# A transformer layer on eight cores: x turned plain and modulated in place, first modulation sums shared by TensorE and VectorE, last quarter of the modulation rows summed in the attention

## The edit

Four things are changed together.

- The pieces of x are turned in another order, all features of the first half of the tokens first, and ScalarE copies them out of PSUM without modulation (`turned`). The modulation is done in place on `hT` afterwards, on VectorE for the first block of features of each stage (both blocks in stage 0) and on ScalarE for the second block of stages 1 to 3. The turning no longer waits for a modulation sum.
- In stage 0, four of the eight products of the modulation sum are done by TensorE as matmuls with a moving side one column wide (`first_mods_pe`), and the other four by VectorE.
- The squares, and the scaling by the inverse root, are split between ScalarE and VectorE (squares: two tiles of the first half and one of the second on ScalarE, five on VectorE; scaling: one tile of each half on ScalarE, three on VectorE). A square root on a constant stands ahead of them on ScalarE. `w_first` is loaded in four quarters, between the halves of the modulation weights.
- Of the 32 units of the rows, the last 8 are loaded once the recurrence has got to its last chunk, into other slots, and summed one after each head's `t` part of the attention on VectorE. The first 24 stay beside the projections.

```diff
     add("mods1", [[(0, w_mod[s])] for s in range(STAGES)])
-    add("first", [[(0, w_first)]])
     add("aq", whole(w_in, AQ, 2 * HALF))
...
 
-        hx_pieces = [(kc, hf) for kc in range(KC) for hf in range(2)]
+        hx_pieces = [(kc, hf) for hf in range(2) for kc in range(KC)]
         STAGE_KC = KC // STAGES
-        STAGE_PIECES = 2 * STAGE_KC
+        SQUARES_ACT = ((0, 1), (4,))
 
...
         def xnorm_act(act):
+            squared = 0
+
+            def turned(j0, j1):
+                for j in range(j0, j1):
+                    kc, hf = hx_pieces[j]
+                    act.wait_ge(hx_mm, j + 1)
+                    act.activation(hT[:, kc, hf * HALF:(hf + 1) * HALF], hx_bank(j), ACT.Copy).then_inc(hx_act, 1)
+
+            act.wait_ge(pool_const, 1)
+            act.activation(st[:, 7, 0:1], eps[:, 0:1], ACT.Sqrt)
             for hf in range(2):
                 act.wait_ge(x_in[hf], 16)
-                for t in range(4 * hf, 4 * hf + 4):
-                    if t:
-                        act.wait_ge(sq_done, t)
+                for t in SQUARES_ACT[hf]:
+                    if squared:
+                        act.wait_ge(sq_done, squared)
                     act.activation(njunk, xbuf[:, t, :], ACT.Square, accum_out=st[:, 0, t:t + 1]).then_inc(sq_done, 1)
+                    squared += 1
+                if hf:
+                    turned(0, 4)
                 act.wait_ge(ms_done, hf + 1)
...
                 act.activation(st[:, 2, o], st[:, 1, o], ACT.Sqrt).then_inc(rt_done, 1)
-            act.wait_ge(xn_ready, 1)
-            for t in range(4, 8):
+                if hf:
+                    turned(4, 6)
+                act.wait_ge(xn_ready, hf + 1)
+                t = 4 * hf + 3
                 act.activation(xbuf[:, t, :], xbuf[:, t, :], ACT.Copy, scale=st[:, 5, t:t + 1]).then_inc(xn_act, 1)
-            for j, (kc, hf) in enumerate(hx_pieces):
-                act.wait_ge(hx_mm, j + 1)
-                act.wait_ge(mods_done, 2 * (kc // STAGE_KC) + 2)
-                act.activation(hT[:, kc, hf * HALF:(hf + 1) * HALF], hx_bank(j), ACT.Identity,
-                               bias=mods[:, 1, kc:kc + 1], scale=mods[:, 0, kc:kc + 1]).then_inc(hx_act, 1)
+            turned(6, len(hx_pieces))
+            for s in range(1, STAGES):
+                modulate_act(act, s)
 
...
         def xnorm_dve(dve, step):
+            squared = 0
             for hf in range(2):
                 o = slice(4 * hf, 4 * hf + 4)
-                dve.wait_ge(sq_done, 4 * (hf + 1))
+                dve.wait_ge(x_in[hf], 16)
+                for t in range(4 * hf, 4 * hf + 4):
+                    if t not in SQUARES_ACT[hf]:
+                        step(dve.tensor_tensor_reduce(out=relu[0], in0=xbuf[:, t, :], in1=xbuf[:, t, :], scale=1.0,
+                                                      scalar=0.0, op0=ALU.mult, op1=ALU.add, accum_out=st[:, 0, t:t + 1]))
+                squared += len(SQUARES_ACT[hf])
+                dve.wait_ge(sq_done, squared)
                 dve.tensor_scalar(st[:, 1, o], st[:, 0, o], 1.0 / D, EPS, ALU.mult, ALU.add).then_inc(ms_done, 1)
...
                 rsqrt_dve(dve, step, o)
-                if hf == 0:
-                    for t in range(4):
-                        dve.tensor_scalar(xbuf[:, t, :], xbuf[:, t, :], st[:, 5, t:t + 1], None,
-                                          ALU.mult).then_inc(xn_done, 1)
-                else:
-
-                    dve.sem_inc(xn_ready, 1)
+                dve.sem_inc(xn_ready, 1)
+                for t in range(4 * hf, 4 * hf + 3):
+                    dve.tensor_scalar(xbuf[:, t, :], xbuf[:, t, :], st[:, 5, t:t + 1], None, ALU.mult).then_inc(xn_done, 1)
+
+        def modulate_dve(dve, kc):
+
+            dve.wait_ge(hx_act, KC + kc + 1)
+            dve.wait_ge(mods_done, 2 * (kc // STAGE_KC) + 2)
+            dve.tensor_scalar(hT[:, kc, :], hT[:, kc, :], mods[:, 0, kc:kc + 1], mods[:, 1, kc:kc + 1], ALU.mult, ALU.add
+                              ).then_inc(h_mod, 1)
+
+        def modulate_act(act, s):
+
+            kc = STAGE_KC * s + 1
+            act.wait_ge(hx_act, 2 * KC + s - 1)
+            act.wait_ge(mods_done, 2 * s + 2)
+            act.activation(hT[:, kc, :], hT[:, kc, :], ACT.Identity, bias=mods[:, 1, kc:kc + 1],
+                           scale=mods[:, 0, kc:kc + 1]).then_inc(hx_act, 1)
 
...
 
-            dve.wait_ge(hx_act, 2 * KC)
+            dve.wait_ge(h_mod, STAGES + 1)
+            dve.wait_ge(hx_act, 2 * KC + STAGES - 1)
             dve.wait_ge(first_mm, 4)
...
             kc, hf = hx_pieces[j]
-            pe.wait_ge(xn_act if hf else xn_done, 4)
+            pe.wait_ge(xn_done, 3 * (hf + 1))
+            pe.wait_ge(xn_act, hf + 1)
             if j >= 2:
...
         def first_pe(pe):
-            w = wslots[slot_of[seg0["first"]]]
-
             def tokens(kc, t):
-                return pe.matmul(first_bank(t), hT[:, kc, t * P:(t + 1) * P], w[:, kc, 2 * P:FIRST_W],
+                return pe.matmul(first_bank(t), hT[:, kc, t * P:(t + 1) * P], first_w[:, kc, 2 * P:FIRST_W],
                                  start=False, stop=(kc == KC - 1 and t % 2 == 1))
...
                 for f in range(2):
-                    ins = pe.matmul(bank(4)[:, f * P:(f + 1) * P], w[:, kc, f * P:(f + 1) * P], hT[:, kc, O0:S],
+                    ins = pe.matmul(bank(4)[:, f * P:(f + 1) * P], first_w[:, kc, f * P:(f + 1) * P], hT[:, kc, O0:S],
                                     start=False, stop=(kc == KC - 1 and f == 1))
...
 
-            for i in range(5):
+            for i in (0, 1, 2, 3, 4, 7):
                 pe.matmul(bank(i), premask[:, 0, :], premask[:, 0:4, :].rearrange("p t n -> p (t n)"), start=True,
                           stop=False)
-            xnorm_pe(pe, 0)
-            xnorm_pe(pe, 1)
+            for j in range(KC):
+                xnorm_pe(pe, j)
+            first_mods_pe(pe)
+            turned = KC
+            for j in range(2):
+                xnorm_pe(pe, turned)
+                turned += 1
+            mods_pe(pe, 0)
             for s in range(STAGES):
-                mods_pe(pe, s)
+                pe.wait_ge(m_in[s], 32)
+                kcs = range(STAGE_KC * s, STAGE_KC * (s + 1))
+                for kc in kcs:
+                    if s and kc == kcs[-1]:
+                        pe.wait_ge(hx_act, 2 * KC + s)
+                    else:
+                        pe.wait_ge(h_mod, s + 2 if s else kc + 1)
+                    for hf in range(2):
+                        if 0 < s < STAGES - 1 and (kc, hf) == (kcs[-1], 1):
+                            mods_pe(pe, s + 1)
+                        for t in range(4 * hf, 4 * hf + 4):
+                            ins = tokens(kc, t)
+                            if kc == KC - 1 and t % 2:
+                                ins.then_inc(first_mm, 1)
+                        if turned < len(hx_pieces):
+                            xnorm_pe(pe, turned)
+                            turned += 1
                 if s == 0:
-                    weights(pe, seg0["first"])
-                kcs = range(STAGE_KC * s, STAGE_KC * (s + 1))
-                for i in range(STAGE_PIECES):
-                    j = STAGE_PIECES * s + i
-                    kc, hf = hx_pieces[j]
-                    pe.wait_ge(hx_act, j + 1)
-                    for t in range(4 * hf, 4 * hf + 4):
-                        ins = tokens(kc, t)
-                        if kc == KC - 1 and t % 2:
-                            ins.then_inc(first_mm, 1)
-                    if j + 2 < len(hx_pieces):
-                        xnorm_pe(pe, j + 2)
+                    mods_pe(pe, s + 1)
                 for kc in kcs:
...
         def mods_sum_dve(dve, step, n):
+
             w = wslots[slot_of[seg0["mods1"] + n]]
             acc = ada_acc[n]
+            k0 = 0 if n else MODS_PE
             dve.wait_ge(w_in_s[slot_of[n]], 16)
-            step(dve.tensor_scalar(acc, w[:, 0, :], c_sb[:, 0:1], None, ALU.mult))
-            for kc in range(1, KC):
+            if n == 0:
+                dve.wait_ge(m_in[n], 32)
+            step(dve.tensor_scalar(acc, w[:, k0, :], c_sb[:, k0:k0 + 1], None, ALU.mult))
+            for kc in range(k0 + 1, KC):
                 if kc == KC // 2:
-                    dve.wait_ge(m_in[n], 16)
+                    dve.wait_ge(m_in[n], 32)
                 ins = dve.scalar_tensor_tensor(out=acc, in0=w[:, kc, :], scalar=c_sb[:, kc:kc + 1], in1=acc,
...
 
+        MODS_PE = KC // 2
+
+        def first_mods_pe(pe):
+
+            w = wslots[slot_of[seg0["mods1"]]]
+            pe.wait_ge(silu_c, 1)
+            pe.wait_ge(w_in_s[slot_of[seg0["mods1"]]], 16)
+            for kc in range(MODS_PE):
+                for q in range(2 * STAGE_KC):
+                    pe.matmul(bank(7)[:, q:q + 1], w[:, kc, q * P:(q + 1) * P], c_sb[:, kc:kc + 1], start=False,
+                              stop=False)
+
         def mods_pe(pe, s):
...
```

(58 more changed lines are left out.)

## What the kernel has to compute

```python
def modulate(xn, shift, scale):
    return xn * (1.0 + scale[:, None, :]) + shift[:, None, :]

# D = 1024, S = 1024
sh1, sc1, g1, sh2, sc2, g2 = jnp.split(jax.nn.silu(c) @ w_ada[l] + b_ada[l], 6, axis=-1)
h = modulate(rms(x), sh1, sc1)
proj = h @ w_in[l]
aq, akv, iq, ik, iw, bq, bk, bv, bz, ba, bb = jnp.split(proj, offsets, axis=-1)
ya = dsa_attention(aq, akv, iq, ik, iw, q_gain[l], k_gain[l], w_uv[l])   # top 256 keys by an index score, softmax
yb = gated_deltanet(bq, bk, bv, bz, ba, bb, conv_w[l], a_log[l], dt_bias[l], gdn_gain[l])
x = x + g1[:, None, :] * (jnp.concatenate([ya, yb], axis=-1) @ w_out[l])
h = modulate(rms(x), sh2, sc2)
y = peer(h, w_query[l], sub_keys[l], u_tab[l], v_tab[l])                 # 8 heads x 16 gathered experts per token
x = x + g2[:, None, :] * y
```

## The kernel as it stood

| what | value |
|---|---|
| time of three runs | 837.57 us median (837.36 to 885.72) |
| the profiled execution | 841.44 us, span of its slowest core 839.7 us, spans of all cores 827.1 to 839.7 us |
| PE busy, whole span | 671.0 us (80%) |
| DVE busy, whole span | 496.4 us (59%) |
| ACT busy, whole span | 303.3 us (36%) |
| turning of x, L547 on PE, 64 records | 11.1 us |
| first projections of the tokens, L558 on PE, 128 records | 27.2 us |
| products of the first modulation, L628 on DVE, 28 records | 21.1 us, 752 ns each |
| products of the four rows, L670 on DVE, 64 records | 48.1 us, 751 ns each |
| multiply and sum of 128x1024, L2007 on DVE | 1224 ns each |
| loads of w_rows, 32 | 512.0 KB each, 5.4 us from issue to landing |
| chain that ended last, whole span | PE 53%, DMA 26%, DVE 12%, ACT 4% |

### Profiler output for the unedited kernel

How to read it: one execution, slowest core, us unless ns; L and a number is a source line. 1 busy time by engine, 2 the same in 40 slices (tenths; PEclk the granted TensorE clock), 3 DMA queues, 4 the chain that set the end, 5 groups by cost and what they waited for, 6 DMA issues and landing times.

```text
span 839.7 us, 8063 instructions; the slowest of 8 cores (827.1 to 839.7 us)
## 1 busy us (share of the span) xinstructions
PE 671.0 (80%) x2602; PEld 394.8 (47%) x2602; DVE 496.4 (59%) x1183; ACT 303.3 (36%) x683; POOL 170.6 (20%) x198
## 2 busy tenths in 40 slices
PE   3489999999997999899896893966748387477666
PEld 1487554444655999676595341322213133132222
DVE  0744657756688889442483956557484654834434
ACT  3523467648775733443213130312112031221111
POOL 2002001111101000000031352433415243253220
PEclk9599888889989999999987898898979878698899
DMA  7994945518321030603779899999999999999995
GB/s 238 337 280 161 292 156 153 199 63 288 101 63 26 11 105 1 225 2 110 241 237 354 262 332 340 342 344 327 333 346 336 331 338 343 341 335 343 329 337 180
DMA packets 51835, 199.00 MB, mean 237 GB/s; under 512 B 14609, under 2 KB 15377, under 8 KB 34129
## 3 DMA queue, kind: packets, MB, share of 16 engines
q0 software_dynamic: 23408, 151.27, 53.2%
q1 hardware_dynamic: 28386, 47.22, 17.8%
HBM read 197.39 MB, written 1.08 MB: 236 GB/s over the span
## 4 chain that ended last, share of the span: by engine, by line
PE 53%; DMA 26%; DVE 12%; ACT 4%; issue 3%; SPq 1%; POOL 0%; POOLq 0%; DVEq 0%; ACTq 0%
DMA arena<-uv_tab,idx 20%; PE pair L2138 18%; PE pair L1868 11%; PE pair L1821 4%; PE pair L558 3%; DMA arena<-uv_tab,half_idx 3%; DMA arena<-x 2%; PE pair L1678 2%; PE pair L1631 1%; PE pair L1596 1%; DVE arena L2007 1%; DVE m_ix L1920 1%; PE pair L767 1%; PE pair L1304 1%; PE pair L1349 1%
## 5 line engine op out<-in xcount | busy, mean ns | idle before, releaser
L1868 PE MATMUL pair<-arena,diag 128*128 128x512 f32 x512 | 261.9, 668 | 119.2 <-ACT diag L1901 117.6
L2007 DVE CUSTOM_DVE_ANT_0 arena<-arena 128x1024 f32<-128x1024 f32 x128 | 155.4, 1224 | 148.7 <-DMA arena<-uv_tab,idx 148.5
L1868 PEld LDWEIGHTS pair<-arena,diag 128*128 128x128 f32 x512 | 105.9, 214 | 275.4 <-ACT diag L1901 157.3
L1792 POOL DMA_INDIRECT arena<-uv_tab,idx x126 | 132.9, 1054 | 403.2 <-PE pair L1868 221.0
L2138 PE MATMUL pair<-arena 128*128 128x512 f32 (+1 forms) x368 | 157.0, 590 | 0.0
L1901 ACT ACTIVATE diag<-ident,act 128x128 f32<-128x128 f32 x128 | 45.8, 395 | 197.9 <-DVE act L1994 180.4
L2138 PEld LDWEIGHTS pair<-arena 128*128 128x128 f32 x368 | 70.2, 209 | 76.5 <-issue 76.5
L670 DVE SCALAR_TENSOR_TENSOR own_rows<-arena,c_sb,own_rows 128x512 f32<-128x512 f32 x64 | 48.1, 751 | 18.0 <-DMA arena<-w_rows 16.2
L1912 ACT ACTIVATE gel<-dots 128x2 f32<-128x2 f32 (+1 forms) x66 | 13.3, 202 | 100.1 <-DVE dots L2007 100.1
L686 POOL DMA_DIRECT2D arena<-w_rows x32 | 17.1, 534 | 115.9 <-DVE own_rows L670 115.9
L833 ACT ACTIVATE own_rows<-arena,cut 128x1024 f32<-128x1024 f32 x32 | 36.5, 1141 | 0.3
(11 more groups left out here) (310 smaller groups left out, 841.2 us busy)
## 6 DMA issues: line engine op xcount, KB each, us to landing
arena<-w_rows POOLq DMA_DIRECT2D x32, 512.0 KB, 5.4
arena<-w_in SPq DMA_DIRECT2D x6, 2048.0 KB, 16.7
arena<-w_mod SPq DMA_DIRECT2D x8, 1024.0 KB, 31.9
arena<-w_query SPq DMA_DIRECT2D x4, 2048.0 KB, 9.3
arena<-x SPq DMA_DIRECT2D x2, 2048.0 KB, 15.3
arena<-w_out SPq DMA_DIRECT2D x2, 2048.0 KB, 10.1
arena<-row_tab SPq DMA_DIRECT2D x2, 1024.0 KB, 8.8
arena<-row_tab SPq DMA_DIRECT2D x4, 512.0 KB, 4.2
```

The costliest lines, as they stand in the source:

```text
L1792: pool.indirect_dma_start(out=ring[j % RING], out_offset=None, in_=uv_tab[:, :], in_offset=row).then_inc(row_in[j % RING], 16)
L1868: ins = pe.matmul(bank(hf), diag[j % 4][:, :], uv[:, D + hf * HALF:D + (hf + 1) * HALF], start=(j == 0), stop=(j == NJ - 1))
L2007: dve.tensor_tensor_reduce(out=junk[j % 2], in0=uv[:, 0:D], in1=h2, scale=1.0, scalar=0.0, op0=ALU.mult, op1=ALU.add, accum_out=dots[:, j: ...
```

## Expected

Up to 78.0 us the kernel was taken as bound by a wait, then by TensorE. From 837.6 us, minus 5.0 us at the start, plus 1.5 us in the attention, gave 834.1 us, range 829 to 840 us.

## Measured

The kernel needs nearly the same time, 0.38% more.

| | before | after |
|---|---|---|
| median of 20 runs | 839.04 us | 841.02 us |
| ratio of the runs, 95% interval | | 1.0038 (1.0021 to 1.0055) |
| the profiled execution | 841.44 us | 838.21 us |
| its spans, mean of the eight cores | 833.3 us | 828.8 us |
| its mean granted clock, lowest to highest core | 0.881 to 0.908 | 0.900 to 0.923 |

The change made the kernel slower by 0.38%, some 3.2 us. This ratio leaves out the slow executions, in which the cores of a die show a lower granted clock; the medians hold all 20 runs and differ by 2.0 us. The two profiled executions stand the other way round: the granted clock of TensorE was higher in the one after. They are therefore compared by stages, and where possible on one core at equal clock. On core 7, whose mean clock was 0.902 before and 0.900 after, the span is 4.2 us longer after (832.3 to 836.5 us).

A forecast was written before the change was run, and what follows sets the result against it.

The forecast's parts named there:

- the cost of the row units in the attention: Attention: eight units of 1.5 us fit VectorE's idle time but delay some maxima, first may wait for a load: plus 1.5 us.
- the possible wait for a load of 5.4 us: Attention: the first row unit may wait for a load of 5.4 us, counted within the plus 1.5 us.
- The gain at the start: Start to end of queries: the last queries end near 73 us instead of 78.0 us, 5 us sooner, reaching the kernel's end.
- The first token products: Start, TensorE: adds the sum at about 36 us, begins tokens near 38 us, 1.5 us later than before.
- From there to the end of the queries: TensorE from the first tokens to the last queries: some 33 us of work left, plus 2 us of waits.
- waits for the in-place modulation: Token products to end of queries: TensorE waits 2 us for in-place modulation.
- 6.8 us of turning: Start: eight pieces of turning, some 0.85 us each, move from TensorE's full stretch into its idle time from about 22 us.
- The row products that leave the projections give nothing: Projections: 12 us of row products removed from beside a full TensorE (40.00 of 40 us) gain nothing.
- The prediction's own way to the other side: Turning and thin matmuls wholly at low clock, tokens at 42 us, each attention head held up 0.7 us: 842 us.

## Review

### Why the prediction was wrong

It forecast 834.1 us from a kernel of 837.6 us, a gain of about 0.4%. The kernel came out slower by 0.38% (1.0021 to 1.0055), with a median of 841.02 us against 839.04 us. The direction failed by one term of the sum, the cost of the row units in the attention.

**The main cause of the measured outcome is the wait for the first late load of row weights in the attention.** The prediction had put everything that the 8 row units do there at 1.5 us, the possible wait for a load of 5.4 us included, by holding VectorE's idle time (it was busy 19.03 of 40 us) against their 12 us of products. They cost 6.2 us on the mean of the cores (attention 37.2 to 43.4 us), and 7.6 us on core 7, the slowest. The load is issued only when the recurrence has got to its last chunk, on core 7 at 340.35 us, and the unit's turn comes at 344.7 us. The load landed after 8.8 us. A load of 2048 KB had been issued 2.13 us ahead of it and two more of row weights came right behind it; issued alone, 14 us ahead of the others, it landed in 4.2 us. VectorE takes its work in program order, so the maximum of the third head stood behind the wait, and ScalarE's exponentials and TensorE's turning behind the maximum.

Two runs show it. With this load alone issued one chunk sooner, and every product where it was, the attention took 38.5 us in place of 44.9 us and the ratio went from 1.0018 to 0.9943 on the same chip. With the loads as they were and the first unit taken two heads later, the attention took 38.8 us and the ratio was 0.9935. The products themselves thus cost 1.3 to 1.6 us, close to the 1.5 us of the prediction; what was mis-sized is the wait, which it took as next to nothing.

That the maximum stood behind the unit agrees with what the Trainium skill states in "PSUM — Partial Sum Buffer", section "Engine vs sequencer instructions", that VectorE's queue is strictly first in, first out: here the maximum started at 350.78 us, right behind the unit. The Trainium skill's "DMA: Bandwidth & Descriptors", section "Rules for kernel authors", advises to issue a DMA early and to wait on its semaphore late. The two repairs are these two halves: the load one chunk sooner was worth 0.75%, and the unit two heads later brought the kernel to 0.9935.

The wait cost more than its length. VectorE waited 4.2 us on the mean of the cores in the execution with 44.9 us of attention, and the attention was 6.3 us shorter without it. The other 2.1 us fit TensorE's clock: in the 5 us behind the wait it was granted 0.50 to 0.66 on every core, and 1.00 there without the wait. In the first profile of the changed kernel 16 matmuls took 3.38 us on core 7, right after TensorE had been idle for 5.86 us, and 1.95 us on core 1, where it had been idle for 3.83 us and the clock stayed at 1.00. The prediction had no term for this.

**The gain at the start was right in kind and too large.** It was put at 5 us. The queries ended 3.3 us sooner on the mean of the cores (76.0 to 72.7 us), and the new start alone made the kernel faster by 0.26% (2.2 us). The first token products were expected 1.5 us later than before, as TensorE was to be late with its turning and thin matmuls. They began 0.2 us sooner on the mean of the cores (35.2 to 35.0 us); on core 7, where they began 2.0 us sooner (36.3 to 34.31 us), TensorE had turned the eight pieces of the first half by 25.7 us and did the 32 thin matmuls in 3.63 us, up to 29.2 us, ahead of VectorE's part of the sum, which ended at 31.06 us. From there to the end of the queries 35 us were forecast, with 2 us of waits for the in-place modulation. That figure is itself 1.6 us short: 41.4 us now, less 6.8 us of turning, plus 2 us of waits, is 36.6 us. On five cores the stretch took 36.2 to 36.4 us, and on cores 0, 1 and 7 39.8 to 40.0 us. The forecast wait was there on all eight (2.0 us for ScalarE, at 52.37 us on core 7); what was not foreseen is the clock behind it on these three. Windows of core 7 after (stretch, length, busy PE, PEld, DVE, ACT, POOL, PEclk, DMA share, GB/s), then one of core 2:

```profile
40.00:50.00 10.00, 9.66 (x68) 9.35 (x68) 5.23 (x11) 2.39 (x4) 0.00 (x0) 1.00 0.98 312
50.00:60.00 10.00, 8.04 (x34) 7.75 (x33) 5.82 (x10) 3.08 (x3) 0.00 (x0) 0.66 0.89 235
60.00:70.00 10.00, 10.00 (x66) 10.00 (x66) 6.67 (x11) 1.24 (x1) 0.00 (x0) 1.00 0.99 307
```
```profile
50.00:60.00 10.00, 8.04 (x54) 7.77 (x53) 7.10 (x12) 3.08 (x3) 0.00 (x0) 1.00 0.87 274
```

After that wait the granted clock was 0.66 on core 7 from 50 to 60 us, a mix of the two levels of 1.2 and 2.4 GHz, and eight records of token products took 3.07 us. On core 2, with the same wait, it stayed at 1.00. The kernel before, whose waits in this stretch were 1.2 us each, ran at 1.00 from 50 to 60 us on all eight cores.

**"The row products that leave the projections give nothing" held only at the lower clock.** The prediction read this from a TensorE that was busy 40.00 of 40 us at a granted clock of 0.88. At 0.92, core 7 took 172.0 us before and 171.7 us after. In later runs on another chip, at 0.98 to 1.00, the kernel before needed 163.7 us and TensorE waited for VectorE on every core, up to 5.6 us; the changed kernel, with 24 of the 32 units there, needed 159.8 us on every core. So there the move of the rows gives back 3.9 us. The products are not all of it: VectorE stood waiting for loads of row weights for 15.6 us with 32 units and for 3.8 us with 24, and no run separates the two.

**The sum.** On core 7, at equal clock: minus 4.0 us at the start, minus 0.3 us in the projections, minus 1.6 us in the stretches between the queries, the projections and the attention, plus 7.6 us in the attention, which is plus 1.7 us at the end of the attention. Its whole span was 4.2 us longer; 2.4 us of this lie in the gathers of the experts, which the change does not touch, and no run explains them. At full clock, on the mean of the cores: minus 2.0 us to the end of the queries (76.8 to 74.8 us), minus 3.9 us in the projections, minus 0.9 us from there to the attention (87.2 to 86.3 us), plus 7.7 us in the attention (37.2 to 44.9 us), which is plus 0.9 us; measured plus 0.18%, 1.5 us. The gathers of the experts took 376.3 to 376.5 us in the three profiles at full clock, and 373.3 and 375.1 us in the two profiles of before and after. That the ratio was 1.0038 at first and 1.0018 later may be due to the clock, as the projections gave nothing back at the lower one. But the two intervals (1.0021 to 1.0055 and 1.0002 to 1.0034) overlap, so it is not shown by the times.

The prediction's own way to the other side gave 842 us, close to what was measured, but by another path: tokens that start at 42 us, and 0.7 us lost at each head. The tokens started at 35.0 us, and most of the loss was at one head.

### What to carry to other kernels

Work moved into an engine's idle time is paid by when its data lands and by what stands behind it in program order: look up when the load can be issued at the earliest, what is in flight ahead of it, and at what time the consumer's turn comes. One wait of 2.6 to 5.8 us ahead of a maximum, with the lower clock behind it, cost 6.3 us, and 12 us of products cost 1.3 to 1.6 us. Where the slots come free one after another, issue each load as its own slot is freed, or put its first consumer further back.

That an engine is full says only that others are hidden at the clock of that profile. When TensorE's granted clock rises from 0.9 to 1.0, the second engine can show: see how much slack VectorE has left before taking a removal from it as worth nothing, and count its waits for loads with its busy time.

### What the runs showed of the hardware

The same projections took 175.4 us (granted clock 0.90 on the mean of the cores from 80 to 230 us) and 163.7 us (0.98 to 1.00) in two profiled executions of the same kernel, the one before. This is larger than any part of the change. Two single profiled executions, 841.44 us before and 838.21 us after, pointed the wrong way, while 20 runs of each did not.

One wait of 2.0 us of TensorE was followed by a mean granted clock of 0.66 to 0.76 from 50 to 60 us on cores 0, 1 and 7, and of 1.00 on the five others, in the same execution. What makes the difference between the cores is not shown. In the attention, the clock behind the late maximum was 0.50 on core 7, after TensorE had been idle for 5.86 us, and stayed at 1.00 on core 1, after 3.83 us.
